# Four modulation units moved into the backward pass of the output projection, a bank for the second q piece, and gate before norm

**Trace summary.** One profiled execution on the slowest core, in us unless ns is written; L12 is line 12 of the kernel. 1 busy time (PEld: TensorE's weight loads), 2 busy tenths in 40 slices (PEclk: granted clock), 3 DMA queues, 4 the chain that ended last, 5 costly groups with the idle time before them and its releaser, 6 DMA issues.

```text
span 1564.2 us, 32379 instructions; the slowest of 8 cores (1557.5 to 1564.2 us)
## 1 busy us (share of the span) xinstructions
PE 1433.9 (92%) x12052; PEld 856.0 (55%) x12052; DVE 618.4 (40%) x1525; ACT 460.7 (29%) x1012; POOL 151.5 (10%) x188
## 2 busy tenths in 40 slices
PE   1349799889899999999999999999999999999995
PEld 0128687567655886644444544444444444444584
DVE  0032476647764577220014323323313323313467
ACT  2354434445764587213210010010010010010044
POOL 1001033001000010100000000000000000000033
PEclk9999899989799999999999999999999999999998
DMA  9999999989994679994444444543543543545159
GB/s 196 238 163 165 165 173 175 156 139 165 163 167 94 146 134 260 203 144 81 83 80 76 87 82 67 96 81 60 101 81 58 98 81 64 91 80 128 28 69 162
DMA packets 107240, 190.81 MB, mean 122 GB/s; under 512 B 10400, under 2 KB 27664, under 8 KB 107088
## 3 DMA queue, kind: packets, MB, share of 16 engines
q0 software_dynamic: 79408, 151.53, 60.9%
q1 hardware_dynamic: 27680, 37.20, 8.3%
HBM read 315.02 MB, written 18.31 MB: 213 GB/s over the span
## 4 chain that ended last, share of the span: by engine, by line
PE 82%; DVE 5%; DMA 4%; ACT 3%; issue 3%; SPq 2%; another core or an unknown queue 0%; DVEq 0%; ACTq 0%; POOLq 0%
PE ps L1716 30%; PE ps L1728 30%; PE ps L1620 7%; PE ps L1391 5%; DMA XT<-xT 3%; PE ps L1493 2%; SPq L439 2%; PE ps L1468 2%; PE ps L1359 1%; DMA ring<-win_u 1%; DVE GV L705 1%; PE ps L1549 1%; DVE tmpa L649 1%; PE ps L1597 1%; DVE GO L747 1%
## 5 line engine op out<-in xcount | busy, mean ns | idle before, releaser
L1728 PE MATMUL ps<-HID,fring 128*128 128x512 bf16 (+3 forms) x3200 | 480.7, 311 | 0.0
L1728 PEld LDWEIGHTS ps<-HID,fring 128*128 128x128 bf16 x3200 | 251.7, 98 | 220.7
L1293 ACT ACTIVATE rl<-ps 128x512 f32<-128x512 f32 (+2 forms) x200 | 85.7, 458 | 659.6 <-PE ps L1716 659.3
L1716 PE MATMUL ps<-MTA,fring 128*128 128x512 bf16 (+2 forms) x1600 | 268.9, 311 | 1.7 <-ACT GU L1231 1.7
L1716 PE MATMUL ps<-GU,fring 128*128 128x512 bf16 (+2 forms) x1600 | 268.8, 311 | 0.0
L981 DVE TENSOR_TENSOR ACC<-ps,ACC 128x512 f32<-128x512 f32 (+2 forms) x352 | 173.4, 516 | 226.6 <-PE ps L1728 225.7
L927 DVE TENSOR_TENSOR HID<-rl 128x512 bf16<-128x512 f32 (+2 forms) x192 | 93.1, 512 | 349.6 <-ACT rl L1293 349.6
L1716 PEld LDWEIGHTS ps<-GU,fring 128*128 128x128 bf16 x1600 | 125.8, 98 | 114.7
L1716 PEld LDWEIGHTS ps<-MTA,fring 128*128 128x128 bf16 x1600 | 125.6, 98 | 114.9 <-issue 1.8
L561 POOL DMA_DIRECT2D fring<-wff_u x64 | 47.4, 741 | 740.1 <-PE ps L1728 361.9
L1391 PE MATMUL ps<-ring,HT 128*128 128x256 bf16 x720 | 86.1, 280 | 14.8 <-DMA ring<-win_u 10.4
(11 more groups left out here) (231 smaller groups left out, 1346.7 us busy)
## 6 DMA issues: line engine op xcount, KB each, us to landing
fring<-wff_u POOLq DMA_DIRECT2D x64, 1024.0 KB, 9.0
ring<-wada_u POOLq DMA_DIRECT2D x40, 1024.0 KB, 19.5
ring<-win_u POOLq DMA_DIRECT2D x12, 1024.0 KB, 20.6
ring<-wout_u POOLq DMA_DIRECT2D x10, 1024.0 KB, 18.5
XT<-xT SPq DMA_DIRECT2D x16, 608.0 KB, 37.1
fring<-wada_u POOLq DMA_DIRECT2D x8, 1024.0 KB, 9.0
xc<-xT SPq DMA_DIRECT2D x16, 256.0 KB, 5.1
xc<-xT SPq DMA_DIRECT2D x32, 128.0 KB, 7.3
```

Source lines behind the costliest of these rows:

```text
L1293: e.activation(rl[G % 2][:, 0:n], ps[FBANK[(1, G)]][:, 0:n], AF.Relu).then_inc(f1_a, 1)
L1716: i = e.matmul(ps[FBANK[(1, G)]][:, 0:n], w[:, kc, j % 2, :], tiles_of(MTA if kc < 8 else MTG, kc % 8, (o, n)), start=kc == 0, stop=kc == 15)
L1728: i = e.matmul(ps[FBANK[(2, G)]][:, 0:n], w[:, k8, (m % 4) * 128:(m % 4 + 1) * 128], HID[:, (g * 8 + k8) % 16, o:o + n], start=k8 == 0, st ...
```

**Starting point.**

| what | us |
|---|---|
| time before, three executions | 1566.18, 1602.03, 1624.19 |
| the profiled execution's own time | 1565.83 |
| its span, slowest core | 1564.2 |
| spans of the eight cores | 1557.5 to 1564.2 |
| granted TensorE clock, mean of each core | 0.983 to 0.988 |
| TensorE busy | 1433.9 |
| VectorE busy | 618.4 |
| ScalarE busy | 460.7 |
| 16 DMA engines, queue of GpSimd | 60.9% of the span |

**Computes.**

```python
def trunk_layer(x, c, attend, w_ada, b_ada, g_pre_mix, w_in, gmlp_v_gain, gmlp_w_s, gmlp_b_s,
                g_attn_out, g_gmlp_out, w_out, g_post_mix, g_pre_ff, w_ff1, w_ff2, g_post_ff):
    sh_m, sc_m, gt_m, sh_f, sc_f, gt_f = adaln_params(c, w_ada, b_ada)   # silu(c) @ w_ada + b_ada
    h = rmsnorm(x, g_pre_mix) * (1 + sc_m) + sh_m
    q, k, v, gu, gv = jnp.split(h @ w_in, SPLITS, axis=-1)
    ...
    attn_out = attend(q, k, v)          # window 128, 16 heads of 64, 2 kv heads, bias and sinks
    gmlp_out, v_rows = gmlp_spatial_gate(jax.nn.gelu(gu), jax.nn.gelu(gv), gmlp_w_s, gmlp_b_s, gmlp_v_gain)
    merged = jnp.concatenate([rmsnorm(attn_out, g_attn_out), rmsnorm(gmlp_out, g_gmlp_out)], axis=-1)
    x = x + gt_m * rmsnorm(merged @ w_out, g_post_mix)
    h = rmsnorm(x, g_pre_ff) * (1 + sc_f) + sh_f
    f = jnp.square(jax.nn.relu(h @ w_ff1)) @ w_ff2
    x = x + gt_f * rmsnorm(f, g_post_ff)
    return x, k, v, v_rows
```

**Modification.** Modulation units 36 to 39 leave the ring and the attention slots. They are loaded into the two WX buffers once the attention is done with that memory, used in the backward pass behind k = 2, 3, 5 and 7 through PSUM bank 5, and evicted between residual rows; the two output units in WX are loaded behind them. The other ten units take every second slot from 2 to 20. q piece 1 gets PSUM bank 5, and the q evictions on ScalarE come ahead of the exponentials of their slot. In the gate's loop on VectorE gate s comes ahead of norm s-1.

```diff
@@ -202,14 +202,13 @@
 
     ADA_AFTER = {6: 19, 7: 20}
     ADA_STEP = {7: 21, 11: 22, 13: 23, 16: 24, 19: 25}
-    ADA_SLOT = {2 + 5 * i_ // 3: 26 + i_ for i_ in range(12)}
-    ADA_SLOT.update({23: 38, 27: 39})
+    ADA_SLOT = {t_: 26 + i_ for i_, t_ in enumerate((2, 4, 6, 8, 10, 12, 14, 16, 18, 20))}
+    ADA_LATE = {2: 36, 3: 37, 5: 38, 7: 39}
     T_WO = 22
     RINGU = [("a", n_) for n_ in range(16)]
     RINGU += [("h", 0), ("a", 16), ("h", 1), ("a", 17), ("h", 2), ("a", 18)]
     RINGU += [("i", 6), ("a", 19), ("i", 7), ("a", 20), ("i", 8), ("a", 21), ("i", 9), ("a", 22), ("a", 23), ("i", 10), ("a", 24), ("a", 25)]
-    RINGU += [("i", 11)] + [("a", n_) for n_ in range(26, 30)] + [("i", 12)] + [("a", n_) for n_ in range(30, 38)]
-    RINGU += [("o", 0), ("a", 38), ("o", 1), ("o", 2), ("a", 39)] + [("o", u_) for u_ in range(3, 8)]
+    RINGU += [("i", 11), ("a", 26), ("a", 27), ("a", 28), ("i", 12)] + [("a", n_) for n_ in range(29, 36)] + [("o", u_) for u_ in range(8)]
 
     def last_use(pos):
 
@@ -252,7 +251,7 @@
         return RINGU.index(("o", u))
 
     WOL = [(u_, HOME[pos_out(u_)], NTH[pos_out(u_)]) for u_ in range(8)]
-    WOL += [(2, 5, 1), (1, 6, 1)] + [(u_, WOL[7][1], WOL[7][2] + 1 + i_) for i_, u_ in enumerate((0, 7))]
+    WOL += [(2, 5, 3), (1, 6, 3)] + [(u_, WOL[7][1], WOL[7][2] + 1 + i_) for i_, u_ in enumerate((0, 7))]
     FSLOT = [(3600, 5648, 7696, 9744, -2048)[HOME[pos_out(u_)]] for u_ in range(3, 8)] + [20496, 50384]
     NF = len(FSLOT)
     fring = [sb("fring%d" % i, o, [UNITW], BF16) for i, o in enumerate(FSLOT)]
@@ -328,8 +327,8 @@
     UNIT_END += [G_FM + NFM + 8, NIN]
     GSTEP = [1, 4, 5, 8, 9, 11, 12, 14, 15]
 
-    def qp_bank(i):
-        return ps[6 if i % 2 == 1 and i >= 3 else 3]
+    QSLOT = list(range(16))
+    QBANK = [3, 5, 3] + [6, 3] * 6 + [6]
 
     SLOTS = [("p", i_ // 2, i_ % 2) for i_ in range(8)] + [("p", i_ % 4, 2 + i_ // 4) for i_ in range(8)]
     SLOTS += [("p", qb_, m_) for qb_ in range(4, 8) for m_ in range(4)] + [("s", i_, 0) for i_ in range(4)]
@@ -586,12 +585,17 @@
                 e.dma_start(out=Vc.rearrange("p a b -> p (a b)"), in_=cv_d, max_dma_last_dim=4096).then_inc(ld_kvc, 16)
         for pos in range(pos_in(9) + 3, len(RINGU)):
             load(pos)
-        for i in range(2):
-            if i == 0:
+        for n in range(36, 40):
+            if n == 36:
                 e.wait_ge(at_ex, NS)
-            else:
+            elif n == 37:
                 e.wait_ge(at_tr, NS)
                 e.wait_ge(at_pv, NS - 1)
+            else:
+                e.wait_ge(ada_mm, n - 1)
+            e.dma_start(out=WX[n % 2], in_=wada_d[ada_order[n]], max_dma_last_dim=4096).then_inc(ld_wx[n % 2], 16)
+        for i in range(2):
+            e.wait_ge(ada_mm, 39 + i)
             e.dma_start(out=WX[i], in_=wout_d[2 - i], max_dma_last_dim=4096).then_inc(ld_wx[i], 16)
         for i, (u, slot, _) in enumerate(WOL[10:12]):
             e.wait_ge(wo_mm, (wo_done(1, 7), wo_done(2, 0))[i])
@@ -772,7 +776,6 @@
         for s_ in range(1, 9):
             if s_ == 3:
                 ada_evict(21, 7)
-            gate_norm(s_ - 1)
             gate(s_)
             if s_ == 3:
                 e.wait_ge(v_tr, 1)
@@ -791,6 +794,7 @@
                 ada_evict(22, 7)
             if s_ == 6:
                 ada_evict(23, 7)
+            gate_norm(s_ - 1)
         ada_evict(24, 7)
 
         def scores(t):
@@ -886,7 +890,7 @@
             if 0 <= t - 5 < NP and SLOTS[t - 5][2] == 3:
                 out_norm(SLOTS[t - 5][1])
             if t in ADA_SLOT:
-                ada_evict(ADA_SLOT[t], 7 if t < T_WO else 6)
+                ada_evict(ADA_SLOT[t], 7)
         for part in range(2):
             e.wait_ge(at_pv, NP + 2 * part + 2)
             for kvh in range(2):
@@ -930,6 +934,8 @@
         e.wait_ge(rb2_a, 1)
         for i in range(16):
             residual(i)
+            for n in {5: (36, 37), 9: (38,), 12: (39,)}.get(i, ()):
+                ada_evict(n, 5)
         e.wait_ge(cst2, 2)
         e.wait_ge(rb3_a, 1)
         for i in range(4):
@@ -1193,7 +1199,7 @@
         def q_evict(i):
 
             w_, j, (o, n) = QP[i]
-            idx, bank = 2 * (w_ - 9) + j, qp_bank(i)
+            idx, bank = 2 * (w_ - 9) + j, ps[QBANK[i]]
             e.wait_ge(in_mm, G_FM + NFM + i + 1)
             x = e.activation(MTA[:, o // 128:o // 128 + 2, idx, :], bank[:, 0:256].rearrange("p (t c) -> p t c", t=2), AF.Identity, scale=-0.125)
             if n == 320:
@@ -1203,10 +1209,10 @@
         for t in range(NS + 2):
             if T_WO < t <= T_WO + 16:
                 out_evict(t - T_WO - 1)
+            if t - 1 in QSLOT:
+                q_evict(QSLOT.index(t - 1))
             if t < NS:
                 exps(t)
-            if 1 <= t <= 16:
-                q_evict(t - 1)
             if t == 1:
                 gate_stat(8)
             if t == 2:
@@ -1349,7 +1355,12 @@
             return ring[HOME[pos]]
 
         def ada_unit(n, bank):
-            w = unit(pos_ada(n)).rearrange("p (k j c) -> p k j c", k=16, j=2)
+            if n < 36:
+                w = unit(pos_ada(n))
+            else:
+                e.wait_ge(ld_wx[n % 2], 16 * (n // 2 - 17))
+                w = WX[n % 2]
+            w = w.rearrange("p (k j c) -> p k j c", k=16, j=2)
             if 2 <= n < 16:
                 e.wait_ge(ada_ev, n - 1)
             elif n >= 16:
@@ -1485,12 +1496,14 @@
 
             w_, j, (o, n) = QP[i]
             w = unit(pos_in(w_)).rearrange("p (k j c) -> p k j c", k=16, j=2)
-            if i == 3:
+            if i == 1:
+                e.wait_ge(gm_go, 9)
+            elif i == 3:
                 e.wait_ge(gm_cp, 9)
-            elif i >= 1:
-                e.wait_ge(in_ev, G_FM + NFM - N_V + (i if i < 3 else i - 1))
+            elif i >= 2:
+                e.wait_ge(in_ev, G_FM + NFM - N_V + max(q_ for q_ in range(i) if QBANK[q_] == QBANK[i]) + 1)
             for kc in range(16):
-                x = e.matmul(qp_bank(i)[:, 0:n], w[:, kc, j, :], HT[:, kc, o:o + n], start=kc == 0, stop=kc == 15)
+                x = e.matmul(ps[QBANK[i]][:, 0:n], w[:, kc, j, :], HT[:, kc, o:o + n], start=kc == 0, stop=kc == 15)
             x.then_inc(in_mm, 1)
 
         def scores_bank(t, half):
@@ -1568,6 +1581,7 @@
                     e.wait_ge(at_o, t)
                 else:
                     e.wait_ge(vz_v, 2)
+                    e.wait_ge(in_ev, G_FM + NFM - N_V + 2)
                 for s_ in range(4):
                     half = s_ % 2
                     for kb in range(2):
@@ -1582,8 +1596,6 @@
                 e.wait_ge(in_ev, NIN - N_V)
             else:
                 e.wait_ge(at_oc, qb)
-            if qb in (4, 5):
-                e.wait_ge(ada_ev, 35 + qb)
             for c in range(8):
                 x = e.transpose(ps[6].bitcast(BF16)[:, c * 128:(c + 1) * 128], ON[qb % 2][:, c * 128:(c + 1) * 128], ident_b)
             x.then_inc(at_ot, 1)
@@ -1640,15 +1652,14 @@
                 out_transpose(SLOTS[t - 6][1])
             if 0 <= t - 3 < NS:
                 values(t - 3)
-            if t < len(QP):
-                q_piece(t)
+            if t in QSLOT:
+                q_piece(QSLOT.index(t))
             if t in ADA_SLOT:
-                if t > T_WO:
-                    e.wait_ge(at_oc, (t - 9) // 4 + 1)
-                ada_unit(ADA_SLOT[t], 7 if t < T_WO else 6)
+                ada_unit(ADA_SLOT[t], 7)
             if T_WO <= t < T_WO + 16:
                 if t == T_WO:
-                    e.wait_ge(ada_ev, 38)
+                    e.wait_ge(ada_ev, 36)
+                    e.wait_ge(in_ev, NIN - N_V)
                     e.wait_ge(at_oc, 4)
                 else:
                     wo_sumsq(t - T_WO - 1)
@@ -1677,6 +1688,8 @@
                     for c in range(8):
                         x = e.matmul(ps[6][:, 0:TS], ones_b, SQS[:, c * 64:(c + 1) * 64], start=c == 0, stop=c == 7)
                     x.then_inc(sm_ss, 1)
+            if k in ADA_LATE:
+                ada_unit(ADA_LATE[k], 5)
             for i in X1S[0].get(k - 2, ()):
                 x1_sumsq(i)
         for k in range(16):
@@ -1684,6 +1697,7 @@
             if k == 0:
                 wo_sumsq(46)
                 wo_sumsq(47)
+                e.wait_ge(ada_ev, 40)
             elif k >= 2:
                 wo_sumsq(46 + k)
             if k >= 4:
```

**Predicted.** TensorE's order of work was taken to set the time between 262 and 556 us, with the FFN untouched. 1565.8 - 5 (q) - 1 (gate) + 3.5 (stalls) = 1563.3 us; predicted 1563, range 1552 to 1575.

**Outcome.** The kernel now needs 0.79% more time.

| | before | after |
|---|---|---|
| median, compared in alternation | 1573.8 us | 1578.64 us |
| lowest of 9 executions each | 1565.67 us | 1577.29 us |
| ratio of the undisturbed executions, 95% interval | | 1.0079 [1.0065, 1.0093] |
| profiled execution, time and span | 1565.83, 1564.2 us | 1580.05, 1578.4 us |

The changed kernel is 0.8% slower, 12.4 us on 1566. (The medians also hold executions disturbed by a lower clock on half of the chip; the ratio leaves them out.)

A forecast was written before the change was run, and what follows sets the result against it.

The forecast's parts named there:

- Stalls in the backward pass: Backward pass: late units and two output units loaded into the same two buffers add 3 to 4 us of stalls.
- The strongest way to the other side: Backward pass: late loads chain, TensorE stalls 3 us at each of four uses, low clock; about 1577 us, within 2%.
- Moving the units costs no matmul time, a sum of zero: 3.2 us leave attention slots and first sixteen output groups and return in the backward pass; sum zero.
- The q bank and the order of the q evictions: Start of attention: 4.3 us of waits and 3.2 us through the clock should go; 5 of 7.5 us counted.
- the returning wait at the maxima: Start of attention: some wait comes back on VectorE's maxima, so 5 of 7.5 us are counted as gain.
- The gate ahead of the norm: Gate loop: VectorE leaves its 20.4 us wait for ScalarE's statistics; TensorE's gate-output waits only 2.0 us; 1 us gain.
- The change within 2%: Whole kernel: slightly faster, within 2%, chance 0.95; 0.02 for faster and 0.03 for slower by over 2%.

The follow-up runs named there:

- the kernel with the early part of the change alone: Kernel before with only the second q piece in its own bank, q evictions ahead of exponentials, gate s ahead of norm s-1: 1557.96 us, ratio 0.9982.

**Why the prediction was wrong.**

The main cause of the measured outcome, 0.8% slower, is a chain of weight loads in the backward pass of the output projection. Four modulation units and two output units pass through two buffers there, each load waiting for the matmuls of the unit before it. With all four units' matmuls and additions left in place and the chain taken away (two units not loaded, the output units loaded right behind the first two), the kernel took 1560.4 us, ratio 0.9998 to the kernel before [0.9985, 1.0011], where the changed kernel has 1.0079; the backward and last pass fell from 91.9 to 76.9 us, against 71.0 in the kernel before. With two units moved instead of four and every weight loaded and used, they took 74.8 us.

- **Stalls in the backward pass, forecast at 3 to 4 us. This is the step that failed.** The mechanism was named, the third and fourth late unit and the two output units behind them, but the term was mis-sized: it measures 15.0 us. Three things were missing from the size.
  - The landings. A load was priced at 9.0 to 12.0 us, from the two output units that the kernel before loads into the same buffers, each alone in GpSimd's queue. The third late unit was wanted 8.7 us after its issue, close to the forecast's 8, but landed after 13.6: this one wait is 5.2 us on the slowest core and 3.1 to 6.9 on the eight, about the whole term. The loads of the chain also overlap in their queue: the fourth unit, issued while the third was under way, took 18.7 us, the output units 14.3 and 12.3. The kernel before has a further load, alone in the queue beside the residual's rows, at a DMA share of 1.02, and it took 12.0 us; so engines near 1 are not enough to explain 18.7. What the overlap adds was not tried by itself.
  - The lateness adds up along the chain. The output units, wanted from about 532 us on before and loaded at 491 and 502, were issued at 529 and 538. With only the loads of the third and fourth late unit taken away, 6.4 us of 12.4 came back, and the waiting for the output units in these buffers grew from 4.2 to 5.3 us (medians of the cores). With the chain taken away altogether the output units still took 14.6 and 18.9 us to land, but were issued at 503 and 508 us, and the profile shows no wait of TensorE for a load.
  - The clock, which the term left out. TensorE stood still for 5 us and then ran 6 us at a granted clock of 0.50, the 1.2 GHz level, and had 0.59 for 4 us behind the next wait; over 505 to 556 us the clock was 0.93 and 0.87 where it had been 1.00, and the slowest matmuls of 256 columns took 421 ns for 273. The Trainium skill, page "TensorE: Matmul & The Clock Gate", section "What's actually happening", describes two states of the gate, half rate and full rate; the windows of 0.50 and 1.00 agree, and those between hold some of each.
- **The strongest way to the other side, given as about 1577 us and still within 2%.** This is what happened in kind, at 1578.6 us: late loads in a chain, stalls, the low clock. It did not happen in the form given, 3 us at each of the four uses: the first two uses waited for no load, the third 5.2 us and the fourth 0.4 on the slowest core, and the output units behind them 2.4. So that the number came close is in part luck. This case was put behind the likeliest one, without laying its uses and loads out in order of time, and it lay outside the range of 1552 to 1575.
- **Moving the units costs no matmul time, a sum of zero.** Nearly. Ahead of the backward pass their leaving gained 4.1 us against the kernel with the early part of the change alone (3.2 in the slots to 21, 0.9 behind), somewhat more than their 3.2 us of matmuls. In the backward pass, with the chain of loads taken away, 5.9 us were left: their 3.2 us of matmuls, 1.2 us of waiting for the bank, a wait of 0.5 to 2.0 us whose cause stays open, and a small rest. So moving them costs some 2 us even without the chain.
- **The q bank and the order of the q evictions, forecast at 5 us.** Alone they gained 1.4 us in the slots and nothing that the time shows, ratio 0.9998 [0.9988, 1.0008]. The 4.3 us of waits for the evictions did go, but the forecast looked for the returning wait at the maxima, and it came from the last gate tile: its norm on VectorE now holds TensorE for 3.0 us, and the q piece behind it still runs at the low rate, 3.41 us in this kernel and 2.67 in the changed one, where others take 1.75.
- **The gate ahead of the norm, forecast at 1 us.** It is worth 2.1 us (67.4 to 65.3 us for the projection beside the gate). VectorE's wait for the statistics fell from 20.4 to 2.9 us in the changed kernel, and TensorE's 2.0 us of waits for gate outputs went. But the 2.5 us of waits on evictions, which the forecast left alone, rose to 3.8, so TensorE's waits account for 0.7 of the 2.1 us; the rest was not traced.
- **The change within 2%.** It was, but with the sign the other way: 2.5 us faster were forecast, 12.4 slower measured.

How much the residual's rows slow the weight loads was not tried by itself: every kernel here has them. The Trainium skill, page "DMA: Bandwidth & Descriptors", section "Queues, rings and completion order", says that each DMA engine takes turns, packet by packet, among the queues that have work for it. By that rule the rows on SyncE's queue would slow the units on GpSimd's. The traces do not contradict it: of the units alone in GpSimd's queue in the kernel before, the one issued at 490.9 us landed in 9.0 us with SyncE's queue at 12% of the engines' time, and the one issued at 514.9 in 12.0 with SyncE's queue at 50%. In the 18.7 us of the changed kernel SyncE's queue had 29% and GpSimd's 75%, for two units at a time: there the other queue's part is smaller and the load slower, so the rule alone does not give it.

**What to carry to other kernels.**

Work that is moved takes its loads with it: before pricing the work, write down for each buffer it uses the time of issue, the landing and the time of need, and do so for the loads that used the buffer before as well, for they now stand at the end of the line. Price a load by its landing in the stretch where it will run, with the transfers that are already there and with the loads of its own queue that will overlap it. Above all issue it early: with the chain taken away the same output units landed in 14.6 and 18.9 us and held nobody up. With two units moved instead of four, both loaded ahead of their use, the kernel took 0.9986 of the time before [0.9976, 0.9996] instead of 1.0079.

**What the hardware showed that was not expected.**

Units of 1 MB through the same queue landed in 8.8 to 18.7 us within one kernel, and a DMA share near 1 does not tell which: at 1.02 a unit alone in the queue landed in 12.0 us, at 1.04 one that overlapped another unit in 18.7. And a stall of 5.2 us for one load was followed by some 6 us (527 to 533 us) in which the granted clock was 0.50. By an estimate from these rows the stall cost TensorE about 3 us more: 5.8 us of busy time there stands for 2.9 at the full clock. Taking away a wait of 4.3 us at the start of the attention returned 1.4 us of stage time, since another engine's wait of 3.0 us lay just behind it.
